# Expert rounds: the small slot's rows gathered as half rows on 128 partitions

**Profile.** How to read it: one execution, slowest core, us unless ns; L and a number is a source line. 1 busy time by engine, 2 the same in 40 slices (tenths; PEclk the granted TensorE clock), 3 DMA queues, 4 the chain that set the end, 5 groups by cost and what they waited for, 6 DMA issues and landing times. The chain is left out here.

```text
span 1672.9 us, 22422 instructions
## 1 busy us (share of the span) xinstructions
PE 1410.1 (84%) x7518; PEld 829.5 (50%) x7518; DVE 671.6 (40%) x1315; ACT 372.2 (22%) x802; POOL 204.6 (12%) x363
## 2 busy tenths in 40 slices
PE   5999999679899888863799806999999999999950
PEld 4665444479556656633355504544455444544420
DVE  3497788520588777661122391111011101111008
ACT  4000111331456554531011200111111111111103
POOL 0000111462400000042000001111111111111101
PEclk9999999879589999976799957999999999999985
DMA  8500000383430000064311025999999999999917
GB/s 275 226 13 1 19 16 19 128 293 113 152 102 2 2 1 2 1 177 121 148 63 64 33 119 215 402 405 405 402 398 402 405 396 387 395 396 390 398 38 287
DMA packets 81239, 326.63 MB, mean 195 GB/s; under 512 B 12319, under 2 KB 46240, under 8 KB 63042
## 3 DMA queue, kind: packets, MB, share of 16 engines
q1 hardware_dynamic: 65130, 287.51, 43.8%
q0 software_dynamic: 15952, 38.14, 6.6%
q10 hardware_dynamic: 80, 0.01, 0.0%
HBM read 310.95 MB, written 29.45 MB: 203 GB/s over the span
## 5 line engine op out<-in xcount | busy, mean ns | idle before, releaser
L1976 PE MATMUL ps<-arena 128*128 128x512 f32 x544 | 240.3, 598 | 0.0
L1976 PEld LDWEIGHTS ps<-arena 128*128 128x128 f32 x544 | 102.1, 190 | 137.2 <-issue 137.1
L540 DVE SCALAR_TENSOR_TENSOR arena<-arena 128x1024 f32<-128x1024 f32 x120 | 147.5, 1283 | 1.2
L373 PE MATMUL ps<-arena 128*128 128x512 f32 (+1 forms) x384 | 141.2, 527 | 0.0
L1637 PE MATMUL ps<-arena 128*128 128x512 f32 x256 | 115.6, 605 | 15.0 <-DVE arena L1752 15.0
L1984 PE MATMUL ps<-arena 128*64 128x256 f32 x1088 | 121.2, 380 | 0.0
L327 PE MATMUL ps<-arena 128*128 128x352 f32 x384 | 116.8, 465 | 3.3 <-issue 2.9
L2028 PE MATMUL ps<-arena 128*128 128x512 f32 x272 | 119.6, 591 | 0.0
L1112 ACT ACTIVATE arena<-ps,arena 128x640 f32<-128x640 f32 (+7 forms) x128 | 89.8, 701 | 111.1 <-DVE arena L1189 104.2
L1017 PE MATMUL ps<-arena 128*128 128x128 f32 x528 | 88.5, 292 | 20.4 <-DVE arena L1207 9.8
L373 PEld LDWEIGHTS ps<-arena 128*128 128x128 f32 x384 | 72.0, 189 | 67.1 <-issue 61.6
(11 more groups left out here) (369 smaller groups left out, 1584.2 us busy)
## 6 DMA issues: line engine op xcount, KB each, us to landing
arena<-in_w_gate SPq DMA_DIRECT2D x34, 2048.0 KB, 9.4
arena<-in_w_up SPq DMA_DIRECT2D x34, 2048.0 KB, 13.9
arena<-in_w_down SPq DMA_DIRECT2D x34, 2048.0 KB, 13.5
arena<-in_x_prompt SPq DMA_DIRECT2D x16, 512.0 KB, 6.5
arena<-in_cache_cmp SPq DMA_DIRECT2D x64, 128.0 KB, 5.7
arena<-in_cache_cmp POOLq DMA_DIRECT2D x64, 128.0 KB, 5.7
arena<-in_cache_sel SPq DMA_DIRECT2D x64, 128.0 KB, 2.5
arena<-scratch_y SPq DMA_DIRECT2D x16, 512.0 KB, 5.9
```

What stands on the lines that cost most here:

```text
L373: mm = pe.matmul(ps[:n, b + o // 512, 0:w], xT[:, k, t * P:t * P + n], w_tm[:, k, o:o + w], start=(k == 0), stop=(k == KT_ - 1))
L540: ins = dve.scalar_tensor_tensor(o, i, dw[:, c, j:j + 1], o, ALU.mult, ALU.add)
L1976: mm = pe.matmul(ps[:, bank, :], xgT_l[:, k, :], w[LARGE][:, k, :], start=(k == 0), stop=(k == KT_ - 1))
```

**Old kernel.**

- median of 3 executions: 1673.9 us (1672.92 to 1676.41)
- the profiled execution's own time: 1674.98 us
- its span in the profile: 1672.9 us
- PE busy: 1410.1 us, 84%
- PEld (weight loads) busy: 829.5 us, 50%
- DVE / ACT / POOL busy: 671.6 / 372.2 / 204.6 us
- HBM read / written: 310.95 / 29.45 MB
- DMA rate in the 13 slices of 41.8 us within the rounds: 387 to 405 GB/s

**Computes.**

```python
xs = concatenate([h, zeros])[slot_tok].reshape(n_chunks, MOE_CHUNK, d)   # rows by expert
def expert_chunk(args):
    xc, e = args
    return (jax.nn.silu(xc @ w_g[e]) * (xc @ w_u[e])) @ w_d[e]           # 1024 -> 512 -> 1024
ys = lax.map(expert_chunk, (xs, chunk_e))
out = segment_sum(ys * slot_w, slot_tok)
```

**Change tried.** The small slot's 64 rows of 1024 are gathered as 128 half rows of 512, so that partition p holds the first half of row p for p < 64 and the second half of row p - 64 above. Four 128x128 transposes turn them, where eight of 64 partitions did. The small slot's gate and up weights are laid out to match: a partition takes two runs of four weight rows (8 KB) where it took one of eight (16 KB). The ids of the half rows (twice the row, plus one on the upper partitions) are needed on 128 partitions. So the table's product is split: one for the large columns, and two of 64 lanes each for the small columns, onto the lower and the upper partitions. A small DMA that copied the small row table to the upper partitions is dropped.

```diff
-        xg_l, xg_s = flat(A3, D), flat(A3 + 1024, D)[0:HF]
+        xg_l, xg_s = flat(A3, D), flat(A3 + 1024, D // 2)
...
+        scratch_h2 = scratch_h.rearrange("r (h n) -> (r h) n", h=2)
...
-                            sp.dma_start(w[s], a[name][bass.ds(e, 1)].rearrange("a (p k) n -> (a p) k n", k=KT_))\
+                            rows_of = a[name][bass.ds(e, 1)].rearrange(w_rows[s], k=KT_) if s == LARGE else \
+                                a[name][bass.ds(e, 1)].rearrange(w_rows[s], h=2, k=KT_ // 2)
+                            into = w[s] if s == LARGE else w[s].rearrange("p (h k) n -> p h k n", h=2)
+                            sp.dma_start(into, rows_of)\
...
             def turn_small():
-                v = xg_s.rearrange("p (m k) -> p k m", k=KT_)
-                for k in range(KT_):
-                    mm = pe.transpose(ps[:, 3, k * HF:(k + 1) * HF], v[:, k, :], ident[:HF, :HF])
+                v = xg_s.rearrange("p (m k) -> p k m", k=KT_ // 2)
+                for k in range(KT_ // 2):
+                    mm = pe.transpose(ps[:, 3, k * P:(k + 1) * P], v[:, k, :], ident)
...
                 for k in range(KT_):
+                    part, q = k // (KT_ // 2), k % (KT_ // 2)
                     for h in range(2):
-                        mm = pe.matmul(ps[HF * h:HF * h + HF, bank, 0:HH], xgT_s[:, k, :],
+                        mm = pe.matmul(ps[HF * h:HF * h + HF, bank, 0:HH], xgT_s[:, q, HF * part:HF * part + HF],
...
                 for q in range(2 * TILES):
                     n = rows(q % TILES)
-                    mm = pe.matmul(ps[:, 2, 0:2 * COLS], one_slot[:n, q, :], by_chunk[:n, q, :],
-                                   start=(q == 0), stop=(q == 2 * TILES - 1))
+                    of_chunk = by_chunk[:n, q, :].rearrange("p (a s c) -> p s a c", a=2, s=2)
+                    pe.matmul(ps[:, 2, 0:COLS], one_slot[:n, q, :], of_chunk[:, LARGE],
+                              start=(q == 0), stop=(q == 2 * TILES - 1))
+                    for h in range(2):
+                        mm = pe.matmul(ps[HF * h:HF * h + HF, 7, 0:COLS], one_slot[:n, q, 0:HF], of_chunk[:, SMALL],
+                                       start=(q == 0), stop=(q == 2 * TILES - 1), tile_position=(0, HF * h))
...
-                act.wait_ge(sem("small_rows"), 1)
-                act.dma_start(rows_f[HF:P, :], rows_f[0:HF, :]).then_inc(sem("rows_doubled"), 16)
```

More of the change, by code:

```diff
@@ L1861, in build @@
         w_up = [flat(A2 + 12288 * s + 4096, 4096).rearrange("p (k n) -> p k n", k=KT_) for s in range(2)]
+        w_rows = ("a (p k) n -> (a p) k n", "a (h p k) n -> (a p) h k n")
         w_down = [flat(A2 + 12288 * s + 8192, 4096).rearrange("p (h k n) -> p h k n", h=2, k=2) for s in range(2)]
         HF = P // 2
-        xg_l, xg_s = flat(A3, D), flat(A3 + 1024, D)[0:HF]
+        xg_l, xg_s = flat(A3, D), flat(A3 + 1024, D // 2)
         xgT_l = flat(A3 + 2048, D).rearrange("p (k n) -> p k n", k=KT_)
-        xgT_s = flat(A3 + 3072, D // 2).rearrange("p (k n) -> p k n", k=KT_)
+        xgT_s = flat(A3 + 3072, D // 2).rearrange("p (k n) -> p k n", k=KT_ // 2)
         hid_l, hid_s = flat(A4, DE), flat(A4 + 512, DE // 2)
@@ L1871, in build @@
         ID = 4 * ROUNDS + 1
-        ids_l, ids_s = ints[:, ID:ID + 1], ints[0:HF, ID + 1:ID + 2]
+        ids_l, ids_s = ints[:, ID:ID + 1], ints[:, ID + 1:ID + 2]
         out_l, out_s = ints[:, ID + 2:ID + 3], ints[:, ID + 3:ID + 4]
         scratch_y2 = scratch_y.rearrange("r (h n) -> (r h) n", h=2)
+        scratch_h2 = scratch_h.rearrange("r (h n) -> (r h) n", h=2)
         HH = DE // 2
@@ L1902, in expert_rows @@
         def expert_rows(pool):
-            places = ((xg_l, ids_l), (xg_s, ids_s))
+            places = ((xg_l, ids_l, scratch_h, TOKENS - 1), (xg_s, ids_s, scratch_h2, 2 * TOKENS - 1))
             def take_ids(s, c, n):
@@ L1911, in gather @@
             def gather(s):
-                into, ids = places[s]
-                pool.indirect_dma_start(into, None, scratch_h,
+                into, ids, table, last = places[s]
+                pool.indirect_dma_start(into, None, table,
                                         bass.IndirectOffsetOnAxis(ap=ids.bitcast(U32), axis=0),
-                                        bounds_check=TOKENS - 1, oob_is_err=False)\
+                                        bounds_check=last, oob_is_err=False)\
                     .then_inc(sem(f"xg_in{s}"), 16)
@@ L2276, in _ @@
                 dve.wait_ge(sem("table_made"), 1)
-                chain(dve.tensor_scalar(empty, ps[:, 2, COLS:2 * COLS], 0.0, 8.0 * TOKENS, ALU.is_equal, ALU.mult))
+                empty2 = empty.rearrange("p (s c) -> p s c", s=2)
+                chain(dve.tensor_scalar(empty2, ps[:, 2:8:5, ROUNDS:COLS], 0.0, 8.0 * TOKENS, ALU.is_equal, ALU.mult))
                 chain(dve.memset(empty[0:1, :], 0.0))
[L2280 to L2284, removed]
+                chain(dve.tensor_tensor(rows_f, empty2[:, SMALL], ps[:, 7, 0:ROUNDS], ALU.add))
+                dve.tensor_tensor(ints[:, 0:ROUNDS], empty2[:, LARGE], ps[:, 2, 0:ROUNDS], ALU.add)
+                chain(dve.tensor_scalar(ints[:, ROUNDS:2 * ROUNDS], rows_f, 2.0, con("upper"), ALU.mult, ALU.add))
+                dve.sem_inc(sem("table_ready"), 1)
+                chain(dve.tensor_tensor(rows_f, empty2[:, SMALL], ps[:, 7, ROUNDS:COLS], ALU.add))
+                dve.tensor_tensor(row_of[LARGE], empty2[:, LARGE], ps[:, 2, ROUNDS:COLS], ALU.add)\
                    .then_inc(sem("large_rows"), 1)
@@ L2287, in _ @@
                 dve.wait_ge(sem("table_ready"), 1)
-                dve.wait_ge(sem("rows_doubled"), 16)
-                dve.tensor_scalar(row_of[SMALL], rows_f, con("upper"), None, ALU.add).then_inc(sem("rows_ready"), 1)
+                dve.tensor_scalar(row_of[SMALL], rows_f, 2.0, con("upper"), ALU.mult, ALU.add)\
+                   .then_inc(sem("rows_ready"), 1)
                 dve.wait_ge(sem("rows_ready"), 1)
```

**Outcome.** About level: a run takes 0.27% less time than it did.

The kernel after takes 1669.3 us (median of 10 executions, 1667.65 to 1673.36); the kernel before, beside it on the same chip, 1674.78 us (1672.88 to 1676.55). The ratio is 0.9973, with a 95% interval of 0.9964 to 0.9982: 4.5 us less, between 3.0 and 6.0. (Ratios are formed from the undisturbed executions, so they can differ a little from the quotient of the medians.) The profiled execution has a span of 1666.5 us, against 1672.9 before.

What follows compares the result with a forecast made beforehand. The prediction took TensorE to set the pace of the expert rounds. From 1673.9 us it took off 8.5 us for the rounds and added 7.5 us net for the table, about 1673 us, range 1664 to 1683.

Steps and rivals of the forecast that it cites:

- TensorE sets the pace, and the transfers can feed a shorter round: Expert rounds: PE is busy throughout a 34.30 us round; one some 0.5 us shorter should still be fed, also from 8 KB runs.
- The forecast's 2% of room: Weight transfers in the expert rounds: about 2% to spare, 0.75 us of a round, at 396 against 405 GB/s.
- The small turn saves half of its 1.02 us: Small slot's transposes in each round: four 128-wide ones should save half of the 1.02 us until the next product's loads.
- 0.3 us of the 0.76 us of idle move behind it: Idle ahead of the small turn: 0.76 us should move behind the turn and shrink, leaving about 0.3 us.
- The idle is the array emptying before another tile shape: Ahead of the small turn: 0.76 us of idle read as the array emptying; 0.39 us after the 256-wide products.
- The table takes 19 to 20 us, 13 us more: Token table ahead of the rounds: 108 records, 18 steps at 1.0 us, the first few 1.6 us, against 6.90 us before.
- The later gather lands 5 us sooner; 7.5 us net: First row gather after the table: issued later, it meets quiet queues, lands some 5 us sooner after issue; 7.5 us net added.
- The strongest slower way: Table and first gather: steps empty the array at the slow pace throughout (30 us), gather gains nothing; near 1688 us; slower 0.30.
- The forecast's "17 us" for this way: Whole kernel, if table steps stay slow and the gather gains nothing: 17 us added after the saving, near 1688 us.
- About 1673 us, 1.0 us less than before: Whole kernel: 1673.9 - 8.5 + 7.5; chances 0.36 faster, 0.34 within 0.2%, 0.30 slower.
- the term of 8.5: Expert rounds: 0.5 us saved a round, times 17 rounds, 8.5 us in all.

**Why the prediction was right, and where its terms were off.**

The main cause of the outcome: TensorE's own order sets the length of an expert round, and turning the small slot's gathered rows with four transposes instead of eight made each round 0.56 us shorter (34.31 to 33.75 us). Over the 17 rounds the traces show 9.8 us less, from the first expert product to the last small down products. Against it, the table that says which row stands where, made once ahead of the rounds and now split into three products a step, took 18.76 us instead of 7.01. Of that, 7.1 us reached the rounds: by so much later, counted from the table's start, came the first expert product.

Three runs show the parts. The kernel before with the split table alone took 7.4 us more (ratio 1.0044), with its round unchanged. The kernel after with its four transposes issued twice lost some 8.7 us, and its round went to 34.23 us. So 0.48 of the 0.56 us are the four products less, and 0.08 us the tile shape and the rest. And with the same products of the table ordered by tile shape, the kernel took 1664.62 us (ratio 0.9947).

The forecast was about 1.0 us less, within a range of 19 us; 4.5 us less (3.0 to 6.0) were measured. The mechanism was right, a gain in the rounds against a price of the table, but several terms came near only because errors cancelled.

Point by point:

- *TensorE sets the pace, and the transfers can feed a shorter round.* Right. From the first turn to the last round TensorE waited for no transfer. Over 400 us of rounds the transfers moved 405 GB/s at a share of 0.99, where they moved 398 GB/s at 0.98 before. The forecast's 2% of room thus fits, but it was read from one round, and most of it is now used. The 8 KB runs brought nothing themselves: the kernel before with these runs and eight transposes to match had a round of 34.38 us and a ratio of 1.0012.
- *The small turn saves half of its 1.02 us, and 0.3 us of the 0.76 us of idle move behind it; 0.5 us a round, 8.5 us in all.* The total was near (0.56 us), partly by luck, as its terms don't add up to 0.5: half of 1.02 and the 0.46 us of idle make 0.97 us, which over 17 rounds would be 16.5 us. The half of the turn was right: four transposes are worth 0.48 us. The gain of 0.46 us from the idle was wrong. The idle ahead of the turn did fall from 0.76 to 0.24 us, and 0.12 us are left behind it. But the turn's first two loads then come at the pace of the 512-wide products that still run, 0.43 us apart, so that idle and pace, together with the smaller step between the columns that the loads read, gave only 0.08 us. From its first load to the next product's the turn takes 0.98 us, against 1.03 us before.
- *The idle is the array emptying before another tile shape.* The sizes fit: 0.76 us behind 512-wide products, 0.39 us behind 256-wide ones, 0.12 us behind the 128-wide transposes, and 0.24 us behind 512-wide ones where the shape stays. The Trainium skill says so in "TensorEngine Tiling (Array Packing)", section Key Properties: changing the tiling mode drains TensorE. The trace agrees, by these numbers and by the 0.16 us that each change of shape in the table cost. The Trainium skill's "TensorE: Matmul & The Clock Gate", in its section "Step-by-step: what each phase is for", says that a weight load's time follows the columns and not the rows. The loads agree in the main: 200 ns at the mean for 64 rows and 128 columns before, 203 ns for 128 rows and 128 columns after, and 135 ns for 128 rows and 64 columns. So twice as many rows in half as many loads are turned in less time.
- *The table takes 19 to 20 us, 13 us more.* 18.76 us, 11.75 us more. The estimate had 1.6 us for the first few steps and 1.0 us for the others, as if the clock rose on the way, as it had before. It didn't: the clock was 0.50 throughout, with 1.03 us for each of 18 steps. The steps were cheaper at the low clock than was reckoned, the two errors nearly cancelled, and the near hit is luck.
- *The later gather lands 5 us sooner; 7.5 us net.* Right: 3.4 us instead of 8.4 us from the end of its issue to the turn, with the queues' share at 0.21 from the table's end to the turn instead of 0.93, and 7.1 us net. With the split table alone, where the gather itself is unchanged, it took 3.4 us as well.
- *The strongest slower way: the table's steps slow throughout, 30 us, and the gather gains nothing, near 1688 us.* The clock did stay low throughout, but the steps took 1.03 us and not 1.6, and the gather gained 5 us. The forecast's "17 us" for this way doesn't follow from its terms: 30 - 6.9 - 8.5 is some 15 us, which does give 1688.
- *About 1673 us, 1.0 us less than before.* The measured 1669.3 us lie within the range. In the traces the rounds gave 1.3 us more than the term of 8.5, and the table cost 0.4 us less than 7.5, which makes 2.7 us. The measured 4.5 us (3.0 to 6.0) are somewhat more, and where the rest lies stays open. One thought is the clock in the profiled execution of before: its table took 6.90 us, where the same table in the kernel with the weight layout alone took 8.62 us, as the clock rose later. If most executions of before were like the latter, its table would be dearer than the profile says. Three other comparisons with the same profile speak against it: from the table's start to the last round, the traces give 7.1 us more for the split table alone, 3.8 us more for the turn issued twice and 8.6 us less for the ordered table, and the ratios give 7.4 us more, 4.2 us more and 8.9 us less. The 3.8 us that the two profiles differ by ahead of the table are no effect of the change: with the table ordered by shape, all else as after, the table starts at 1005.68 us, as in the kernel before (1005.78 us).

**What to carry to other kernels.**

Where an engine runs without a pause through a repeated stage, count what one round saves times the number of rounds, and set against it what the new layout costs once ahead of the loop, on the path to the first round: here 9.8 us against 7.1. A stretch of idle that a change removes is not all gained: the loads behind it may then run at the pace of what goes ahead, and here 0.52 us less idle ahead of the turn came out as 0.16 us at most. When TensorE's tile shape changes back and forth, order the products by shape: the same 108 records of the table took 5.5 us less in two groups, and the kernel 1664.62 us. A delay ahead of a transfer is not passed on whole if the transfer then meets quieter queues; here 11.75 us became 7.1.

**What the runs showed of the hardware that was not expected.**

- TensorE's records fill the whole 18.64 us of the split table, and it was granted 0.50 of the clock to the end. Before, with 128-wide products in one shape, the clock stood at 0.99 in the last 2.4 us of a table of 6.9 us. With the table ordered by shape, 13.2 us long and 64-wide throughout, it also stayed at 0.50.
- The same program part met its clock at different times: the same table took 6.90 us in the profile of the kernel before and 8.62 us in that of the kernel with the weight layout alone, whose clock by windows was

```profile
1004.15:1009.00 4.85, 4.85 (x20) 4.40 (x21) 1.82 (x2) 0.00 (x0) 0.00 (x0) 0.50 1.01 426
1009.00:1012.80 3.80, 3.77 (x18) 3.37 (x17) 0.00 (x0) 0.00 (x0) 0.00 (x0) 0.58 1.01 423
```

- Eight transposes of 64 partitions that read columns 4 elements apart took 1.10 us where those that read columns 8 apart took 1.03 us; the mean load was 215 ns against 200 ns. On 128 partitions, too, the loads with a step of 4 are the longer ones: 203 ns in the small turn after, 194 ns with a step of 8 in the large turn.
